# Folded queries written by tile block, and the fold and context stages in rounds: what runs in column halves of TensorE's array, then what uses all of it

## The edit

Four edits.

1. `qk_hi` and `qk_lo` are written by tile block (`by_block`): the 128 columns of a tile lie side by side. The evictions of the transposed fold read PSUM with steps of four floats instead; `scores_a` reads its weights packed. Likewise `ctx_out` writes `ctx_sb` in order and reads PSUM with steps.
2. The order: a chunk is one round. First all that runs in column halves (fold, own, val, fold, own, val), then all that uses the whole array (turn, context, scores of the chunk before, turn, context). `fold_out`, `ctx_out`, `fold_turn`, `fold_in` and the split of `xn` stand right behind their step, no longer as jobs with a due time. Values come a round after their context. The contexts after the last chunk also go in pairs.
3. For that, odd contexts of the first branch from n = 9 on use the fold's bank; `b1` waits for the first 16 contexts instead of the folds.
4. ScalarE runs one tiny Square at the start, before it waits for any input.

```diff
+    def turn(c, g):
+        plan.emit("fold_turn", c, g)
+        plan.emit("fold_in", c, g)
+    def fold(c, g):
+        step("fold", c, g)
+        plan.emit("fold_out", c, g)
+    def value():
+        if values:
+            step("val", values.pop(0))
     for c in range(CHUNKS):
-        for g in range(2):
-            step("fold", c, g)
-            job(0.2, "fold_out", c, g)
-            job(1.2, "fold_turn", c, g)
-            job(1.9, "fold_in", c, g)
+        fold(c, 0)
+        fill(most=1, least=1)
+        value()
+        fill(least=1)
+        fold(c, 1)
+        fill(most=2)
+        value()
+        fill(least=0 if c else 1)
+        turn(c, 0)
+        if c >= 4:
+            context(d)
+            values.append(d)
+        if c:
+            scores(c - 1)
+        else:
             fill(least=1)
-        if c >= 1:
-            scores(c - 1)
-            fill()
+        turn(c, 1)
         if c >= 4:
-            for d in (2 * (c - 4), 2 * (c - 4) + 1):
-                context(d)
-                fill(least=1)
-                if d:
-                    step("val", d - 1)
-                done = d + 1
-    fill(least=2)
+            context(d + 1)
+            values.append(d + 1)
+            d += 2
+    fill(most=1, least=1)
+    value()
+    fill(least=1)
+    value()
+    context(d)
+    values.append(d)
     scores(CHUNKS - 1)
...
+    for d in range(d, 2 * KT, 2):
+        fill(most=1, least=1)
+        value()
         fill(least=1)
-        step("val", d - 1)
-        fill()
+        value()
...
+        fill()
+        context(d)
+        context(d + 1)
+        values += [d, d + 1]
...
+        def context_bank(n):
+            return bank[3 if n % 2 == 0 or n < KT // 2 else FOLD_BANK if n < KT else 0]
+        turned_fold = turn_bank[:, :].rearrange("p (f n b) -> p f b n", f=2, b=TT)
+        def by_block(folded, c, g):
+            half = CH // TT // 2
+            return folded[:, c % 2, :, :].rearrange("p f (b n) -> p f b n", b=TT)[:, :, :, g * half:(g + 1) * half]
...
-                    hi = qk_hi[:, c % 2, f, :].rearrange("p (n b) -> p b n", b=TT)
-                    lo = qk_lo[:, c % 2, f, :].rearrange("p (n b) -> p b n", b=TT)
+                    hi, lo = tiles(qk_hi[:, c % 2, f, :]), tiles(qk_lo[:, c % 2, f, :])
...
+            act.activation(root_warm[:, :], eps_col[:, :], ACT.Square)
...
-                    act.activation(qk_hi[:, c % 2, :, g * 4 * OWN:(g + 1) * 4 * OWN],
-                                   turn_bank[:, :].rearrange("p (f n) -> p f n", f=2), COPY).then_inc(qk_hi_ready, 1)
+                    act.activation(by_block(qk_hi, c, g), turned_fold, COPY).then_inc(qk_hi_ready, 1)
...
-                    act.activation(ctx_sb[:, n % CTX_RING, :].rearrange("p (n b) -> p b n", b=TT),
-                                   acc[:, :].rearrange("p (b n) -> p b n", b=TT), COPY, scale=gmix_col[:, n % KT:n % KT + 1]
+                    act.activation(ctx_sb[:, n % CTX_RING, :].rearrange("p (n b) -> p n b", b=TT),
+                                   acc[:, :].rearrange("p (b n) -> p n b", b=TT), COPY, scale=gmix_col[:, n % KT:n % KT + 1]
```

More of the change, by code:

```diff
@@ L191, in context @@
         step("ctx", n)
-        job(0.1, "ctx_out", n)
+        plan.emit("ctx_out", n)
+    def turn(c, g):
[4 more added lines that the diff above has]
+        plan.emit("fold_out", c, g)
+    values = []
+    def value():
+        if values:
+            step("val", values.pop(0))
     def scores(c):
@@ L196, in scores @@
         step("scores_a", c)
-        job(0.3, "split", "xn", c)
-    done = 0
+        plan.emit("split", "xn", c)
+    d = 0
     for c in range(CHUNKS):
-        for g in range(2):
-            step("fold", c, g)
-            job(0.2, "fold_out", c, g)
-            job(1.2, "fold_turn", c, g)
-            job(1.9, "fold_in", c, g)
+        fold(c, 0)
[13 more added lines that the diff above has]
+        else:
             fill(least=1)
-        if c >= 1:
-            scores(c - 1)
-            fill()
+        turn(c, 1)
         if c >= 4:
-            for d in (2 * (c - 4), 2 * (c - 4) + 1):
-                context(d)
-                fill(least=1)
-                if d:
-                    step("val", d - 1)
-                done = d + 1
-    fill(least=2)
+            context(d + 1)
[7 more added lines that the diff above has]
+    values.append(d)
     scores(CHUNKS - 1)
@@ L222, in make_plan @@
             job(at + delay, name, b)
-    for d in range(done, KT):
-        context(d)
-        fill(least=1)
-        step("val", d - 1)
-        fill()
[L228 to L233, removed]
+    context(d + 1)
+    values.append(d + 1)
+    d += 2
+    for d in range(d, 2 * KT, 2):
+        fill(most=1, least=1)
+        value()
+        fill(least=1)
+        value()
         if d == KT:
@@ L237, in make_plan @@
             job(3.6, "y_in", 0)
+            plan.flush(everything=True)
         if d == KT + 4:
@@ L240, in make_plan @@
             plan.emit("load", "g_rows")
-    fill(most=2, least=2)
-    step("val", 2 * KT - 1)
+        fill()
+        context(d)
+        context(d + 1)
+        values += [d, d + 1]
+    fill(most=1, least=1)
+    value()
+    fill(most=1, least=1)
+    value()
     job(0.3, "y_out", 1)
@@ L685, in own_step @@
                     if name == "b1":
-                        pe.wait_ge(fold_out_done, 2 * CHUNKS)
+                        pe.wait_ge(ctx_ready, KT)
                     if name in ("a0", "gate1"):
@@ L752, in ctx_bank @@
             def ctx_bank(n):
-                return bank[0] if n >= KT and n % 2 else bank[3]
+                return context_bank(n)
             def ctx_step(n):
@@ L763, in ctx_step @@
                     split_ready("xn", d // 2)
+                if ctx_bank(n) is fold_bank:
+                    pe.wait_ge(fold_out_done, 2 * CHUNKS)
                 former = [m for m in range(n) if ctx_bank(m) is ctx_bank(n)]
@@ L1062, in _ @@
                         act.wait_ge(step_done, W_OF["val", n - CTX_RING] + 1)
-                    acc = bank[0] if n >= KT and n % 2 else bank[3]
-                    act.activation(ctx_sb[:, n % CTX_RING, :].rearrange("p (n b) -> p b n", b=TT),
-                                   acc[:, :].rearrange("p (b n) -> p b n", b=TT), COPY, scale=gmix_col[:, n % KT:n % KT + 1]
+                    acc = context_bank(n)
+                    act.activation(ctx_sb[:, n % CTX_RING, :].rearrange("p (n b) -> p n b", b=TT),
+                                   acc[:, :].rearrange("p (b n) -> p n b", b=TT), COPY, scale=gmix_col[:, n % KT:n % KT + 1]
                                    ).then_inc(ctx_ready, 1)
@@ L1238, in _ @@
                     n = 2 * c + g
-                    part = slice(g * 4 * OWN, (g + 1) * 4 * OWN)
                     dve.wait_ge(qk_hi_ready, n + 1)
-                    dve.tensor_tensor(qk_lo[:, c % 2, :, part], turn_bank[:, :].rearrange("p (f n) -> p f n", f=2),
-                                      qk_hi[:, c % 2, :, part].bitcast(F32), ALU.subtract).then_inc(qk_lo_ready, 1)
+                    dve.tensor_tensor(by_block(qk_lo, c, g), turned_fold, by_block(qk_hi, c, g).bitcast(F32), ALU.subtract
+                                      ).then_inc(qk_lo_ready, 1)
                 elif kind == "soft":
```

## The computation

```python
h = rms_norm(x, g_mix);  proj = h @ w_in           # (512, 12288): q_a k_a v_a z_a q_b k_b v_b z_b g_a g_b
y_a = moba_attention(q_a, k_a, v_a, rel_bias) * silu(z_a)   # 8 heads x 128
y_b = retention(q_b, k_b, v_b) * silu(z_b)                  # 8 heads x 128, decayed scores
x = x + (sigmoid(g_a) * (y_a @ w_a) + sigmoid(g_b) * (y_b @ w_b)) @ w_out
x = x + sigmoid(rms_norm(x) @ w_ple_gate) * (p @ w_ple_proj)
return rms_norm(x, g_final)
```

## Baseline

| | |
|---|---|
| profiled execution | 570.82 us |
| span, core 7 | 569.0 us |
| spans of the eight cores | 547.9 to 569.0 us |
| TensorE busy | 515.8 us (91%) |
| HBM read | 165.25 MB |

### One profiled run, no edit

How to read it: one execution, slowest core, us unless ns; L and a number is a source line. 1 busy time by engine, 2 the same in 40 slices (tenths; PEclk the granted TensorE clock), 3 DMA queues, 4 the chain that set the end, 5 groups by cost and what they waited for, 6 DMA issues and landing times.

```text
span 569.0 us, 6441 instructions; the slowest of 8 cores (547.9 to 569.0 us)
## 1 busy us (share of the span) xinstructions
PE 515.8 (91%) x2668; PEld 300.8 (53%) x2668; DVE 116.7 (21%) x185; ACT 141.2 (25%) x211; POOL 11.1 (2%) x12
## 2 busy tenths in 40 slices
PE   2999897999999799999999998999999989777674
PEld 1757562564555455577577776677767833111111
DVE  2342625501100151313011016201000010001012
ACT  3431525011200132324232224325312310001002
POOL 0000000520000000000000000000000000000000
PEclk9988887888888899999999999999999999999998
DMA  8799786696988999986997989999999999999991
GB/s 244 246 272 340 250 293 194 200 292 200 305 270 246 336 316 325 330 313 209 268 323 237 333 282 325 336 335 314 330 348 325 325 339 335 317 350 336 313 361 73
DMA packets 46365, 166.22 MB, mean 292 GB/s; under 512 B 5456, under 2 KB 5840, under 8 KB 46208
## 3 DMA queue, kind: packets, MB, share of 16 engines
q1 hardware_dynamic: 46320, 165.80, 89.3%
q10 hardware_dynamic: 16, 0.02, 0.0%
HBM read 165.25 MB, written 0.54 MB: 291 GB/s over the span
## 4 chain that ended last, share of the span: by engine, by line
PE 71%; DMA 18%; DVE 4%; ACT 4%; issue 2%; ACTq 0%; DVEq 0%; SPq 0%
PE bank L669 24%; DMA raw<-in_w_stream 17%; PE bank L659 13%; PE bank L660 11%; PE bank L661 11%; PE bank L787 5%; PE bank L733 2%; PE bank L858 2%; DVE slot L1119 1%; DMA raw<-in_x_t 1%; ACT k_swap L1023 1%; DVE xT_lo L1113 1%; PE bank L839 1%; PE bank L794 1%; PE bank L827 1%
## 5 line engine op out<-in xcount | busy, mean ns | idle before, releaser
L669 PE MATMUL bank<-raw,h 128*64 128x512 f32 x256 | 132.9, 651 | 0.2 <-DMA raw<-in_w_stream 0.2
L670 PE MATMUL bank<-raw,h 128*64 128x512 f32 x256 | 132.9, 651 | 0.0
L659 PE MATMUL bank<-xT_hi,slot 128*128 128x512 f32 x128 | 57.6, 450 | 16.8 <-DVE slot L1119 16.8
L669 PEld LDWEIGHTS bank<-raw,h 128*64 128x64 f32 x256 | 33.2, 145 | 60.4 <-issue 56.3
L1064 ACT ACTIVATE ctx_sb<-bank,g_cols 128x512 f32<-128x512 f32 x32 | 38.3, 1198 | 78.9 <-PE bank L661 78.9
L660 PE MATMUL bank<-xT_lo,slot 128*128 128x512 f32 x128 | 56.1, 438 | 0.0
L661 PE MATMUL bank<-xT_hi,slot 128*128 128x512 f32 x128 | 55.7, 436 | 0.0
L669 PE MATMUL bank<-raw,x_f 128*64 128x512 f32 x64 | 34.2, 616 | 13.4 <-DMA raw<-in_w_stream 13.0
L659 PEld LDWEIGHTS bank<-xT_hi,slot 128*128 128x128 f32 x128 | 27.9, 218 | 34.4 <-issue 28.9
L787 PEld LDWEIGHTS bank<-raw,ctx_sb 128*64 128x64 f32 x512 | 29.4, 137 | 14.8 <-issue 11.0
L669 PE MATMUL bank<-raw,m_f 128*64 128x512 f32 x64 | 31.1, 605 | 6.5 <-DMA raw<-in_w_stream 6.5
(11 more groups left out here) (156 smaller groups left out, 681.0 us busy)
## 6 DMA issues: line engine op xcount, KB each, us to landing
raw<-in_w_stream SPq DMA_DIRECT2D x292, 512.0 KB, 11.0
raw<-in_x_t SPq DMA_DIRECT2D x8, 512.0 KB, 8.9
raw<-in_x_n SPq DMA_DIRECT2D x8, 512.0 KB, 10.5
decay<-in_c_decay SPq DMA_DIRECT2D x1, 1024.0 KB, 13.4
h<-in_x_f SPq DMA_DIRECT2D x1, 512.0 KB, 7.2
x_row<-in_x_tok SPq DMA_DIRECT2D x1, 512.0 KB, 8.6
turn_sb<-in_c_turn SPq DMA_DIRECT2D x1, 512.0 KB, 7.4
g_rows<-in_g_final SPq DMA_DIRECT2D x2, 256.0 KB, 11.3
```

Source lines behind the costliest of these rows:

```text
L659: pe.matmul(acc, st_hi, mv_hi, start=first, stop=False)
L669: pe.matmul(acc[0:OWN, :], st, left, start=first, stop=last)
L670: return pe.matmul(acc[OWN:P, :], st, right, start=first, stop=last)
```

## On the chip

Faster: a run takes 2.6% less time than it did.

The changed kernel takes 560.41 us (median of 4 runs, 556.92 to 563.79) against 574.03; the ratio is 0.9739, 95% interval 0.9683 to 0.9795. The forecast was 562.0 in a range of 555.5 to 570.0.

The account below looks back on a forecast made before the run. Transfers were taken as the bound after 343 us, with 15.7 us idle in the fold stage before. Less 3.9 still idle gives 11.8, plus 0.6 for the table: 574.3 - 12.4 = 561.9 us, range 555.5 to 570.0.

Parts of the forecast that it names:

- The bound: Whole kernel: transfers are full after 343 us, so the fold stage can give at most its 15.7 us of idle transfers.
- Packed weights: Scores in the fold stage: packed weight loads save 1.84 us in each of 8 chunks, 14.7 us.
- Switches: Fold stage: 12 fewer changes between column halves and whole array, at 0.27 us there and back, save 3.2 us.
- the 0.3 us of extra work: Fold stage: 33 own steps instead of 36, one more value and one more context add 0.3 us in sum.
- TensorE's stage: First fold to last scores: 130.2 us becomes 113.2 us, 17.0 saved.
- Idle after: Transfers in the fold stage: about 3.9 us still idle after the change, so the end moves by 11.8 us.
- The 8.6 us that the ring takes up: Fold stage before: 24.3 us of slack over transfers, 15.7 shown as idle, so the ring of block slots absorbed 8.6.
- Rival C: Fold-stage rounds: more than 3.3 of 9 slots holding landed blocks stops transfers, 1.5 us in four rounds; 568 us, chance 0.16.
- The table: Kernel start: the Square moves ScalarE's 1.28 us table load into the wait for input, saving 0.6 us.
- The evictions: ScalarE reading PSUM in steps for qk_hi and ctx_out: 0.6 us each, covered by the step behind them.
- The rounds: Fold-stage order: whole-array stretches fall from 22 to 10, saving 3.2 us of TensorE.
- Rival E: Fold stage: denser matmuls lower the clock to 0.81, stage about 139 us, kernel slower at 583 us; chance 0.09.

Follow-up runs that it names:

- packing alone: The kernel before with only qk_hi and qk_lo written by tile block and read packed, order unchanged: ratio 0.9806 (551.67 us against 563.49), 0.9784 on a second chip.

## Review

### Why the prediction was right, and where not

- *The bound*: right. What TensorE gained before 343 us moved the end as far as transfers had idled; single contexts behind it left the ratio where it was (0.9808 and 0.9796). Leaving out a pass on top moved the end, at full clock, by the rest of the idle time only.
- *Packed weights*: 1.84 us a step were forecast, 1.86 measured. In packing alone a step takes 3.86 to 3.90 where it took 5.66 to 5.69, which is 14.3 us over the eight, and the stage got 14.0 shorter (130.2 to 116.2) of the 14.7 forecast.
- *Switches*: 0.27 us there and back was forecast. Packing alone to the changed kernel is 116.3 to 113.5 us, and with the 0.3 us of extra work that makes 3.0 us for 12, 0.25 each. This isn't a clean price: TensorE's busy time fell by more (114.3 to 110.6 us), and in the changed kernel it also waits for blocks that haven't landed, 1.4 us on core 1.
- *TensorE's stage*: 113.2 forecast, 112.4 to 114.2 measured.
- *Idle after*: 3.9 forecast, 1.1 to 6.9 measured, 3.4 on average. One step in it rests on a wrong count: the ring has nine slots only up to the last `keys` steps, whose three high-part slots then join it, so it has twelve in this stage. The 8.6 us that the ring takes up was read from the trace and not worked out from nine, which is why the sum didn't suffer. Rival C did: its threshold of 3.3 landed blocks would be 6.3.
- *The table*: 0.6 us forecast. TensorE does start 0.6 to 0.8 us earlier; at the end nothing was seen, in an interval of 1.2 us to either side. The term is neither confirmed nor refuted. The next transfer, which the prediction didn't look at, takes part of the gain on some cores (8.78 us on core 0).
- *The evictions*: right where a row stood for it (steps of four floats cost nothing, 595 ns). For `ctx_out` 0.6 was taken and 0.69 measured, and in the changed kernel no value waits for it. The rule on PSUM's lines in the Trainium skill (SBUF — State Buffer, "Door 1: The DMA port swizzle") isn't borne out by evictions with steps of four floats (595 ns against 598); with steps of 128 floats the 687 are some 15% more, far from the upper bound of 2.4 us. Its words are on matmuls, which these rows don't test.
- *The rounds*: their effect on the time was put at 3.2 us inside a sum whose other term alone was nearly enough. Packing alone, by the same method: 115.4 us of TensorE less 105.9 of transfers less the ring's 8.6 leaves 0.9 us idle, 14.8 saved, which is 3.0 more than the 11.8 with the rounds. So the prediction's own numbers call the rounds a loss beside packing, and it didn't draw that; measured, the two are level (345.0 and 344.8 us from first fold to the end). The step from idle time to the end is too generous besides: of 15.2 and 14.6 us of idle time saved, 11.7 and 10.9 reached it on the two chips where the rate fell.
- *Rival E*: the clock in the stage was 1.00 on all cores in the profiled execution. In other executions pairs had 0.92 or 0.93 there (117.3 to 118.2 us), and in one with the kernel before a pair had 0.87. So the change isn't needed for it; whether it makes it more frequent isn't shown. It costs time: in that execution of the kernel before the pair took 575.0 and 578.5 us, the pair with the low clock before the fold only 569.9 and 572.3.

On the second chip of the experiments the changed kernel's gain was 11.5 us (0.9796), 10.9 of them from the first fold to the end. In the result it was 13.6 between the medians and 12.5 from the first fold to the end; no experiment explains the 1 us between these two. That 12.4 was forecast and 13.6 came is in part luck: the table's 0.6 wasn't seen, and this 1 us came from nowhere in the sum.

### What to carry to other kernels

Before adding up what edits save on an engine, ask how much idle time the other resource has in that stretch: it caps the sum, and the first edit that reaches the cap makes the rest worth nothing. Take the idle time as an upper bound, and compare the rate per busy microsecond before and after. In this kernel weights read in steps of four floats set the pace of the matmuls by their load (323 ns against 189); moving the step to the eviction that writes them cost nothing. Compare a small shift of the start over all cores, not on one: here cores of one execution differ by up to 2.0 us in it, more than the edit moves.

### What the runs showed of the hardware that I had not expected

- An ScalarE eviction reads PSUM with steps of 4 floats at no cost (595 ns for 128 x 512 against 598 packed) and with steps of 128 floats, and a scale for each partition, 687, while writing SBUF with steps of 4 floats cost 1198. VectorE's subtraction for `qk_lo` (128 x 512) takes 688 to 689 ns with the steps and 688 to 691 packed.
- Once the transfer engines were busy without a gap, they moved less per busy microsecond on two chips (336 to 323 and 340 to 326 GB/s), and hardly less on another (335 to 334).
- The stretch at the low clock isn't the same in each execution: it ended before the first fold in one, reached some 50 us into the fold stage in another (0.92 there, 118 us instead of 113), and in one of the kernel before took the stage from 130.2 us to 140.2 and held for much of the rest (0.87 there). The pairs 0-1, 2-3, 4-5 and 6-7 showed it together.
